# Value steps of a mixture of experts in uneven groups, new rows per stage, and first loads in quarters

## The chip, the cores and the metric

One core of a Trainium2 chip runs the whole program. The metric is the device time of one execution in microseconds (us). The core has five engines with their own instruction streams: TensorE (PE in the profile), VectorE (DVE), ScalarE (ACT), GpSimd (POOL) and SyncE (SP), which meet only by semaphores; 16 DMA engines move data between HBM and the on-chip memory SBUF.

## What is computed

The reference is a decoder trunk of two layers on 512 tokens of width 2048, all in f32:

```python
for i in range(DEPTH):                      # DEPTH = 2
    # i = 0: gated DeltaNet (short convolution, gates b and a, chunked delta rule)
    # i = 1: stick-breaking attention
    mem_o = memory_attention(qm, mem, mem_w_kv[i])
    y = concatenate([mix, mem_o]) @ w_out[i]
    x = layer_norm(DN_ALPHA * x + y, ...)
    f = peer(x, ...)                        # the expert layer
    x = layer_norm(DN_ALPHA * x + f, ...)
# peer, for each token: 32 experts (4 heads, the best 8 of each), and then
h = einsum('td,ted->te', xb, u_tab[eb])     # a "dot" for each expert
act = gelu(h) * gate
f = einsum('te,ted->td', act, v_tab[eb])    # a "value" for each expert
```

The first layer's projection also gives 16 small columns for each token, `b` and `a`, which become the gates of the delta rule.

## The kernel before

The 512 tokens are cut into two halves of 256 (two tiles of 128 tokens). A **unit** is one layer on one half, so there are four: 0 and 1 are the DeltaNet layer, 2 and 3 the attention layer. In each unit TensorE runs through the same stages: `proj` (eight groups of 32 matmuls), `mix` (the delta rule, or attention), `memory`, `out` (the output projection) and `back` (norm, transposes and the queries of tile 0), and then the queries of tile 1. Each group of matmuls fills one of six PSUM banks in turn, in the order of `PLAN`; ACT or DVE empties it. Weights come in chunks of 2 MB (1.5 MB for `out`), issued by SP into the two halves of `W`.

The experts of unit u are worked off **beside the stages of unit u + 1**, mostly on DVE. There are 64 slots for a unit (2 tiles of 32 experts). A slot k has two **rows** of work: a dot (`expert_dot`, L1898: one 1 MB row block of `UR`, gathered from HBM, times `X`, summed up into `hdot`) and a value (`expert_value`, L1922: one gathered 1 MB block of `VR`, times a coefficient, added to the block before it). `UR` and `VR` are rings of three blocks. POOL issues the gathers (L654) in the same order as DVE uses them: a gather into `UR` waits until the dot three before it is done, a gather into `VR` until the value two before it is done, as each value reads the block of the one before. After eight dots ACT makes the Gelu of the eight (`expert_gelu`, L1478) and DVE multiplies by the gates (`expert_coef`, L1909). Before, the order is dot 0 to dot 7, then the coefficient of the group, dot 8, value 0, dot 9, value 1, and so on; the last eight values follow each other without dots.

How many steps come before which bank is set by a table: `ROWS_IN` gives each stage of a unit a number of rows, `HELD_FROM` the step that is reached at the end of `back`, and `STEPS_AT` spreads the rows over the groups of a stage. DVE and ACT call `experts.before(name)` ahead of each bank that they touch, so the bank's own work stands behind those rows. What is left of a unit's experts is done by `between_tiles(u)` (between the routing of tile 0 and that of tile 1; from unit 2 on it is all the rest, with the sum, the norm and `hat`) or, for unit 0's experts, behind the routing of tile 1 of unit 1. `turn_next` on TensorE (L734), which begins the next unit, waits for `hat`.

For the last unit the values are done by TensorE: ACT writes a diagonal matrix of coefficients (L1490), and four matmuls of 512 columns (L1131) add the block of `VR` into four PSUM banks. No stage of another unit runs beside it; this is the **tail**.

The program begins with one load of `XT` (2 MB), one of the first chunk of `W` (2 MB), the small tables and the next chunks. TensorE waits for all of the first and the tables, and then makes `ba` (L745): 32 matmuls with a 128x128 block of `XT` as the stationary operand and 16 columns moving.

## Time and profile before

| what | before |
|---|---|
| median of three runs | 2825.74 us (2822.05 to 2830.43) |
| the profiled execution, its own time | 2835.48 us |
| its span, first to last instruction | 2833.5 us |
| busy: TensorE, DVE, ACT, POOL | 2342.6, 1665.8, 570.8, 732.4 us |
| moved by DMA | 799 MB, 282 GB/s over the span |
| dots on DVE, values on DVE, values on TensorE | 256, 192, 64 |

An idle stretch is given in brackets behind a row, with what ended it. The busy share of an engine is an average over stages with different limits, so each stage is read by itself.

### The profile page before, as it was taken

What the parts mean: (1) busy time and instruction counts of PE and PEld (TensorE: products, weight loads), DVE (VectorE), ACT (ScalarE), POOL (GpSimd) and SP (SyncE); (2) the same over time, 40 slices, a digit from 0 to 9 for tenths busy, and PEclk for the clock granted to TensorE, in tenths of its full rate; (3) what the DMA queues carried; (4) which work ended last, traced back from release to release, by engine and by line L of the source; (5) the groups of instructions that cost most, each with busy time, mean ns of one, the idle gap of its engine ahead of it and who ended that gap; (6) DMA issues with size and microseconds to landing.
All of it is one profiled execution on the core that took longest, in us unless ns stands there. A gap on an engine that the chain in (4) does not pass through costs nothing. (4 is left out here: it accounts for less than half of the span.)

```text
span 2833.5 us, 28952 instructions
## 1 busy us (share of the span) xinstructions
PE 2342.6 (83%) x11684; PEld 1937.6 (68%) x11684; DVE 1665.8 (59%) x2394; ACT 570.8 (20%) x1060; POOL 732.4 (26%) x553
## 2 busy tenths in 40 slices
PE   7999999999678779896998668949997987067788
PEld 7888888888566667795887557948886776023233
DVE  1233321275888875664667777756687668665552
ACT  0422221213222221211023211210342120010101
POOL 1000000011322231301434443113343332434441
PEclk9999999999898889998999879979998998589998
DMA  4421214466876777956999989648999895779996
GB/s 184 151 90 60 90 53 179 155 237 239 340 296 259 268 268 289 393 186 238 376 407 403 390 329 418 259 176 355 401 399 392 319 406 228 271 322 422 379 422 235
DMA packets 93748, 799.38 MB, mean 282 GB/s; under 512 B 10352, under 2 KB 10416, under 8 KB 10544
## 3 DMA queue, kind: packets, MB, share of 16 engines
q0 software_dynamic: 73728, 536.90, 47.7%
q1 hardware_dynamic: 19888, 260.62, 23.5%
q8 instruction: 94, 1.54, 0.2%
q14 instruction: 38, 0.31, 0.0%
HBM read 789.09 MB, written 8.39 MB: 281 GB/s over the span
## 5 line engine op out<-in xcount | busy, mean ns | idle before, releaser
L1898 DVE CUSTOM_DVE_ANT_0 UR<-UR,X 128x2048 f32<-128x2048 f32 x256 | 587.6, 2298 | 300.1 <-DMA UR<-in_peer_u,idx 279.2
L654 POOL DMA_INDIRECT VR<-in_peer_v,idx x256 | 371.4, 1451 | 1180.2 <-DVE VR L1922 954.2
L654 POOL DMA_INDIRECT UR<-in_peer_u,idx x256 | 350.0, 1367 | 888.5 <-DVE gate L1888 578.1
L1922 DVE SCALAR_TENSOR_TENSOR VR<-VR,coef 128x2048 f32<-128x2048 f32 x186 | 437.1, 2350 | 148.2 <-DMA VR<-in_peer_v,idx 139.5
L1131 PE MATMUL acc<-VR,diag 128*128 128x512 f32 x512 | 243.7, 625 | 163.8 <-issue 83.4
L701 PE MATMUL banks<-XT,W 128*128 128x256 f32 x1472 | 325.2, 383 | 3.3 <-ACT XT L1212 3.3
L701 PEld LDWEIGHTS banks<-XT,W 128*128 128x128 f32 x1472 | 281.7, 192 | 45.8 <-issue 7.4
L1131 PEld LDWEIGHTS acc<-VR,diag 128*128 128x128 f32 x512 | 97.6, 199 | 305.3 <-issue 246.8
L709 PE MATMUL banks<-W,MIX 128*128 128x256 f32 x1128 | 258.3, 392 | 30.9 <-DMA W<-in_out_chunks 19.9
L709 PEld LDWEIGHTS banks<-W,MIX 128*128 128x128 f32 x1128 | 221.5, 197 | 67.3 <-issue 35.4
L774 PE MATMUL acc<-XT,W 128*128 128x256 f32 x1024 | 265.9, 407 | 0.0
L774 PEld LDWEIGHTS acc<-XT,W 128*128 128x128 f32 x1024 | 197.6, 202 | 35.2 <-issue 8.6
L1086 PE MATMUL banks<-XT,W 128*128 128x128 f32 x1472 | 171.2, 278 | 6.8 <-DMA W<-in_query_chunks 5.9
L1086 PEld LDWEIGHTS banks<-XT,W 128*128 128x128 f32 x1472 | 168.1, 194 | 10.2 <-issue 8.1
L701 PE MATMUL acc<-XT,W 128*128 128x256 f32 x576 | 127.4, 383 | 2.3 <-ACT XT L1212 2.3
L701 PEld LDWEIGHTS acc<-XT,W 128*128 128x128 f32 x576 | 110.4, 192 | 19.3 <-issue 4.1
L772 PE MATMUL acc<-W,XT 128*128 128x256 f32 x512 | 114.7, 380 | 0.0
L772 PEld LDWEIGHTS acc<-W,XT 128*128 128x128 f32 x512 | 97.0, 191 | 12.8
L1191 ACT ACTIVATE R<-banks 128x512 f32<-128x512 f32 (+1 forms) x53 | 31.2, 588 | 325.0 <-PE banks L701 258.6
L1191 ACT ACTIVATE MIX<-banks 128x256 f32<-128x256 f32 x94 | 36.1, 384 | 298.5 <-PE banks L1086 138.7
L709 PE MATMUL acc<-W,MIX 128*128 128x256 f32 x408 | 89.7, 380 | 2.9 <-DMA W<-in_out_chunks 2.9
L709 PEld LDWEIGHTS acc<-W,MIX 128*128 128x128 f32 x408 | 77.2, 190 | 14.7 <-issue 4.3
(333 smaller groups left out, 2819.4 us busy)
## 6 DMA issues: line engine op xcount, KB each, us to landing
W<-in_gdn_chunks SPq DMA_DIRECT2D x28, 2048.0 KB, 8.8
W<-in_sb_chunks SPq DMA_DIRECT2D x28, 2048.0 KB, 12.0
W<-in_out_chunks SPq DMA_DIRECT2D x32, 1536.0 KB, 10.2
W<-in_query_chunks SPq DMA_DIRECT2D x24, 2048.0 KB, 9.3
W<-in_kv_chunks SPq DMA_DIRECT2D x8, 2048.0 KB, 8.2
X<-in_x SPq DMA_DIRECT2D x3, 2048.0 KB, 11.1
UR<-in_peer_u,idx POOLq DMA_INDIRECT x256, 11.3
VR<-in_peer_v,idx POOLq DMA_INDIRECT x256, 10.1
```

Of the source, the lines that this page charges most:

```text
L654: pool.indirect_dma_start(ring[:, n % RING, :], None, rows, bass.IndirectOffsetOnAxis(idx[:, u % 2, t, s:s + 1], 0)).then_inc(landed[n % R ...
L701: last = pe.matmul(sub(ps, 2)[:, b, :], w[:, k, b * P:b * P + P], src[:, k, :], start=(k == 0), stop=(k == kt - 1))
L709: last = pe.matmul(sub(ps, 2)[:, i, :], src[:, k, t * P:t * P + P], w[:, k, :], start=(k == 0), stop=(k == kt - 1))
L772: last = pe.matmul(ps, a[:, k, cols], w[:, k, :], start=(k == 0), stop=(k == KT - 1))
L774: last = pe.matmul(ps, w[:, k, cols], a[:, k, :], start=(k == 0), stop=(k == KT - 1))
L1086: last = pe.matmul(ps[:, b, :], a[:, k, b * P:b * P + P], xT[:, k, t * P:t * P + P], start=(k == 0), stop=(k == KT - 1))
L1131: last = pe.matmul(acc[:, c, :], a, VR[:, n % RING, 512 * c:512 * c + 512], start=first, stop=(k % SLOTS == SLOTS - 1))
L1191: read(act.activation(dst, src, func, scale=scale), *name)
L1898: dve.tensor_tensor_reduce(a, a, X[:, TU * UNITS[u][1] + k // SLOTS, :], 1.0, 0.0, ALU.mult, ALU.add, hdot[:, gi, k % GROUP:k % GROUP + 1] ...
L1922: dve.scalar_tensor_tensor(out=a, in0=a, scalar=c, in1=VR[:, m % RING, :], op0=ALU.mult, op1=ALU.add).then_inc(v_freed[m % RING], 1)
```

## The change

Six things change. (1) The Gelu groups of a unit are seven of 8 slots and then 4, 2 and 2. (2) The order of dots and values is a table, `ORDER`, of 128 steps, which DVE, ACT, POOL and TensorE all follow: in each group two dots stand ahead of the first value of the group before, and the coefficients are made at that value. (3) `ROWS_IN`, `HELD_FROM`, `BETWEEN_TILES` and `ROUTED_AT` have new numbers, which now count rows of `ORDER`; the places of the norms in the tail are moved with them. (4) The first loads of `XT` and `W` come in four parts each, in turns, and `first_projection` starts on each part as it lands. (5) `ba` is made behind the first projection with `wba` (16 columns) stationary and the 256 columns of `XT` moving, copied out by ACT and turned back by two transposes (`ba_turned`) behind the second projection. (6) ACT has a call more for the steps between the tiles of unit 1.

```diff
+PARTS = 4
...
-    ROWS_IN = ({}, {"proj": 26, "mix": 61, "memory": 5, "out": 22, "back": 5},
-               {"proj": 33, "mix": 50, "memory": 6, "out": 24, "back": 6},
-               {"proj": 28, "mix": 47, "memory": 6, "out": 23, "back": 5})
-    HELD_FROM = (0, 130, 130, 118)
-    BETWEEN_TILES = (8, 130)
-    ROUTED_AT = 26
+    ROWS_IN = ({}, {"proj": 21, "mix": 58, "memory": 4, "out": 19, "back": 8},
+               {"proj": 34, "mix": 45, "memory": 6, "out": 24, "back": 14},
+               {"proj": 28, "mix": 42, "memory": 5, "out": 22, "back": 10})
+    HELD_FROM = (0, 110, 124, 107)
+    BETWEEN_TILES = (4, 115)
+    ROUTED_AT = 20
...
+    SIZES = (8,) * 7 + (4, 2, 2)
+    STARTS = [sum(SIZES[:i]) for i in range(len(SIZES) + 1)]
+    GROUPS = len(SIZES)
+    ORDER, valued = [], 0
+    for g, size in enumerate(SIZES):
+        owed = SIZES[g - 1] if g else 0
+        for i in range(size):
+            ORDER.append(("dot", STARTS[g] + i))
+            upto = STARTS[g] if i == size - 1 else STARTS[g] - owed + owed * i // size
+            while valued < upto:
+                ORDER.append(("value", valued))
+                valued += 1
+    ORDER += [("value", k) for k in range(valued, SLOT_COUNT)]
+    SUM_LAG = 2
+    SUMS_AT = {ORDER.index(("value", SLOTS * (t + 1) - 1)) + SUM_LAG: t for t in range(TU)}
...
+            for i in range(PARTS):
+                part = slice(KT * T // PARTS * i, KT * T // PARTS * (i + 1))
+                sp.dma_start(XT[:, part], xt[:, part]).then_inc(x_turned_landed[i], 16)
+                part = slice(KT * WCOLS // PARTS * i, KT * WCOLS // PARTS * (i + 1))
+                sp.dma_start(W[:, 0, part], first[:, part]).then_inc(first_landed[i] if i < PARTS - 1 else w_landed[0], 16)
...
+            def first_projection():
+
+                ps = sub(group("proj", 0, 0), 2)
+                w = W[:, 0, :].rearrange("p (k c) -> p k c", c=WCOLS)
+                for b in range(2):
+                    for k in range(KT):
+                        if b == 0 and k % (KT // PARTS) == 0:
+                            i = k // (KT // PARTS)
+                            pe.wait_ge(x_turned_landed[i], 16)
+                            pe.wait_ge(first_landed[i] if i < PARTS - 1 else w_landed[0], 16)
...
+                    for k in range(KT):
+                        last = pe.matmul(ps[0:16, 0:T], wba[:, k, :], xT[:, k, :], start=(k == 0), stop=(k == KT - 1))
...
             def expert_step(u, i):
-                k, second = divmod(i, 2)
-                if second:
-                    if 0 <= k - GROUP < SLOT_COUNT:
-                        expert_value(u, k - GROUP)
-                    return
-
-                if k % GROUP == 0 and 0 < k <= SLOT_COUNT:
-                    expert_coef(u, k // GROUP - 1)
-                if k < SLOT_COUNT:
-                    expert_dot(u, k)
-                ended = k - GROUP - LAG
-                if ended > 0 and ended % SLOTS == 0:
-                    expert_sum(u, ended // SLOTS - 1)
+                if i in SUMS_AT:
+                    expert_sum(u, SUMS_AT[i])
+                if i < len(ORDER):
+                    kind, k = ORDER[i]
+                    (expert_dot if kind == "dot" else expert_value)(u, k)
```

How the rows of a table become steps: before, a unit held 130 steps of two per slot, which are 64 dots and 57 values (121 rows), or 118 steps, 59 dots and 51 values (110 rows). After, 110, 124 and 107 steps of `ORDER` are as many rows: 59 dots and 51 values, 64 and 60, 58 and 49. The end of `ORDER` from step 104 on is: dots 56 and 57, values 48 and 49, dot 58, values 50 and 51, dot 59, values 52 to 55, dots 60 and 61, values 56 to 59, dots 62 and 63, values 60 to 63.

TensorE at the very start, before and then after. L745 is `ba`, L701 (after: L771 and L723) the projection, L824 the new `ba`, L830 its transposes:

```order
L745 MATMUL banks<-small_sb,XT 128x16 x32
L701 MATMUL banks<-XT,W 128x256 x96
L701 MATMUL acc<-XT,W 128x256 x32
L794 MATMUL acc<-g,tri_le 128x8
L794 MATMUL acc<-g,tri_gt 128x8
```

```order
L771 MATMUL banks<-XT,W 128x256 x32
L824 MATMUL banks<-XT,small_sb 16x256 x16
L723 MATMUL banks<-XT,W 128x256 x32
L830 MATMUL banks<-ident,R 128x16 x2
L723 MATMUL acc<-XT,W 128x256 x64
```

The 32 short matmuls ahead of the first projection are gone; 16 of 256 columns stand behind it.

DVE at the end of unit 1, from the last row of the routing of tile 1 (`gate`) to the `hat` rows of unit 0's norm, before and then after. The rows on `UR` are dots, those on `VR` values:

```order
L1888 TENSOR_TENSOR gate<-MIX 128x32
L1922 SCALAR_TENSOR_TENSOR VR<-VR,coef 128x2048 x7
L1936 SCALAR_TENSOR_TENSOR X<-X,VR 128x2048
L1943 BN_STATS stats<-X 128x6 x4
L1804 BN_AGGR mv<-stats 128x2 x2
L1788 TENSOR_SCALAR X<-X,mv,rstd 128x1024 x4
```

```order
L1933 TENSOR_TENSOR gate<-MIX 128x32
L1971 SCALAR_TENSOR_TENSOR VR<-VR,coef 128x2048
L1944 ISA UR,hdot<-UR,X 128x2048
L1944 ISA hdot 128x1
L1944 ISA UR,hdot<-UR,X 128x2048
L1944 ISA hdot 128x1
L1956 TENSOR_TENSOR coef<-gel,gate 128x4
L1971 SCALAR_TENSOR_TENSOR VR<-VR,coef 128x2048 x4
L1944 ISA UR,hdot<-UR,X 128x2048
L1944 ISA hdot 128x1
L1944 ISA UR,hdot<-UR,X 128x2048
L1944 ISA hdot 128x1
```

Behind these come two coefficients with two values each, and then the sum. Seven values have become nine values and four dots; a dot and four values more now stand ahead of this routing, between the two tiles.

DVE at the very end, from the last dots to the last sum, before and then after (the values of this unit are on TensorE):

```order
L1898 ISA UR,hdot<-UR,X 128x2048
L1898 ISA hdot 128x1
L1909 TENSOR_TENSOR coef<-gel,gate 128x8
L1936 SCALAR_TENSOR_TENSOR X<-X,acc 128x2048
L1943 BN_STATS stats<-X 128x6 x4
```

```order
L1956 TENSOR_TENSOR coef<-gel,gate 128x4
L1944 ISA UR,hdot<-UR,X 128x2048
L1944 ISA hdot 128x1
L1944 ISA UR,hdot<-UR,X 128x2048
L1944 ISA hdot 128x1
L1956 TENSOR_TENSOR coef<-gel,gate 128x2 x2
L1985 SCALAR_TENSOR_TENSOR X<-X,acc 128x2048
```

The last dot is followed by the coefficients of two and two slots instead of one of eight.

## Rows read from the trace of the kernel before

**Rows 1.** The page, 40 equal slices of the span: busy tenths of TensorE

```profile
PE   7999999999678779896998668949997987067788
```

**Rows 2.** Timeline, start and `ba` of unit 1: start us, us, engine, line, operation

```profile
15.82 13.81 PE L745 MATMUL banks<-small_sb,XT 128*128 128x16 f32 x64 [15.82 <-DMA NV<-in_norms]
29.47 32.71 PE L701 MATMUL banks<-XT,W 128*128 128x256 f32 x140
45.87 0.60 ACT L1191 ACTIVATE R<-banks 128x512 f32<-128x512 f32 x1 [28.72 <-PE banks L701]
59.62 0.60 ACT L1191 ACTIVATE R<-banks 128x512 f32<-128x512 f32 x1 [13.15 <-PE banks L701]
...
607.27 10.52 PE L745 MATMUL acc<-small_sb,XT 128*128 128x16 f32 x64 [1.40 <-ACT XT L1191]
```

**Rows 3.** DMA issues of the first 60 us (size, median us to landing), and SP's timeline

```profile
XT<-in_x_turned SPq DMA_DIRECT2D x1, 2048.0 KB, 7.9
NV<-in_norms SPq DMA_DIRECT2D x1, 64.0 KB, 13.4
...
0.81 0.39 SPq L582 DMA_DIRECT2D XT<-in_x_turned  x1
```

**Rows 4.** Waits of TensorE where a stage or a unit begins, timeline

```profile
750.78 0.66 PE L822 MATMUL banks<-ident,R 128*128 128x128 f32 x2 [15.24 <-issue]
...
1337.38 3.65 PE L734 MATMUL banks<-ident,X 128*128 128x128 f32 x16 [21.68 <-DVE X L1788]
...
1650.59 1.09 PE L1028 MATMUL banks<-ident,XT 128*128 128x128 f32 x4 [32.29 <-DVE XT L1740]
...
1878.11 1.94 PE L734 MATMUL banks<-ident,X 128*128 128x128 f32 x8 [34.03 <-DVE X L1788]
...
2197.35 1.09 PE L1028 MATMUL banks<-ident,XT 128*128 128x128 f32 x4 [20.66 <-DVE XT L1740]
```

**Rows 5.** Stretches: us, busy PE, PEld, DVE, ACT, POOL; PEclk, DMA share, GB/s

```profile
750.00:1041.00 291.00, 227.45 (x1202) 191.71 (x1202) 246.93 (x292) 73.54 (x154) 83.77 (x68) 0.86 0.74 279
...
1466.00:1618.00 152.00, 125.68 (x600) 110.18 (x600) 111.63 (x81) 55.60 (x73) 69.24 (x44) 0.92 0.98 397
```

**Rows 6.** DVE's timeline around the end of unit 1

```profile
1261.21 1.65 DVE L1842 MAX8 MIX<-R 128x8 f32<-128x128 f32 x8 [10.21 <-ACT R L1191]
...
1289.59 4.74 DVE L1922 SCALAR_TENSOR_TENSOR VR<-VR,coef 128x2048 f32<-128x2048 f32 x2
...
1326.14 2.35 DVE L1922 SCALAR_TENSOR_TENSOR VR<-VR,coef 128x2048 f32<-128x2048 f32 x1 [8.17 <-DMA VR<-in_peer_v,idx]
```

**Rows 7.** DVE's timeline in `back` of unit 2 and at its end

```profile
1777.40 2.28 DVE L1898 CUSTOM_DVE_ANT_0 UR<-UR,X 128x2048 f32<-128x2048 f32 x1
...
1794.92 1.22 DVE L1800 TENSOR_TENSOR X<-X,banks 128x1024 f32<-128x1024 f32 x1 [3.47 <-PE banks L1073]
...
1834.86 4.74 DVE L1922 SCALAR_TENSOR_TENSOR VR<-VR,coef 128x2048 f32<-128x2048 f32 x2
...
1866.87 2.35 DVE L1922 SCALAR_TENSOR_TENSOR VR<-VR,coef 128x2048 f32<-128x2048 f32 x1 [0.84 <-DMA VR<-in_peer_v,idx]
```

**Rows 8.** DVE's timeline at the end of unit 3, the last eight values of unit 2

```profile
2404.60 2.35 DVE L1922 SCALAR_TENSOR_TENSOR VR<-VR,coef 128x2048 f32<-128x2048 f32 x1
...
2437.44 2.35 DVE L1922 SCALAR_TENSOR_TENSOR VR<-VR,coef 128x2048 f32<-128x2048 f32 x1 [2.45 <-DMA VR<-in_peer_v,idx]
```

**Rows 9.** TensorE's timeline in the tail

```profile
2665.50 12.33 PE L1131 MATMUL acc<-VR,diag 128*128 128x512 f32 x24 [8.31 <-DVE X L1936]
...
2782.08 31.14 PE L1131 MATMUL acc<-VR,diag 128*128 128x512 f32 x72 [1.27 <-DMA VR<-in_peer_v,idx]
```

**Rows 10.** Stretches of 10 us in the tail, columns as in rows 5

```profile
2650.00:2660.00 10.00, 5.89 (x14) 2.11 (x12) 4.77 (x5) 1.30 (x4) 5.02 (x5) 1.00 1.01 420
...
2670.00:2680.00 10.00, 9.19 (x22) 3.86 (x21) 2.67 (x5) 4.16 (x7) 7.04 (x6) 1.00 0.54 196
...
2780.00:2790.00 10.00, 8.73 (x21) 3.65 (x20) 1.96 (x3) 1.71 (x5) 2.99 (x3) 1.00 0.75 274
```

More of the change, by code:

```diff
@@ L281, in build @@
     STEPS_AT[PLAN["kv", 1, 2]] = (RESIDUAL_WITH_MEMORY - 1, STEPS)
-    NORM_AT = [2 * (15 + 4 * c) for c in range(4)]
-    TILE_NORM_AT = [2 * (GROUP + SLOTS + LAG + 1 + i) for i in (2, 4, 8, 12, 16)]
+    NORM_AT = [24 + 7 * c for c in range(4)]
+    TILE_NORM_AT = [ORDER.index(("value", SLOTS - 1)) + i for i in (5, 9, 16, 23, 30)]
     class Experts:
@@ L1283, in gates @@
             def gates(u):
-                experts.before("ba", u)
+                experts.before("ba_turned", u)
                 act.wait_ge(gate_in, u + 1)
@@ L1462, in queries @@
                 routing_exp(u, 0)
+                if u == RESIDUAL_WITH_MEMORY:
+                    experts.until(u - 1, BETWEEN_TILES[u])
                 query(u, 1, 2)
```

161 lines of the change are left out of this document (87 added, 74 removed).

## The prediction, made before the changed kernel ran

> **What bounds the kernel now.** I read the page first, then the waits of TensorE by stage, then stretches, then DVE's and TensorE's timelines. In the slices TensorE is at nine tenths up to about 640 us [rows 1]: unit 0 has no experts beside it, so whatever is taken from TensorE ahead of it comes off the total. From unit 1 on there are holes. They stand where TensorE waits for DVE, which has rows of experts ahead of what TensorE needs: 15.24 us at the start of `mix` of unit 1, 32.29 and 20.66 us in `memory` of units 2 and 3, and 21.68 and 34.03 us where the next unit waits for `hat` [rows 4]. So the bound changes hands: DVE in `mix` of unit 1 (246.93 us busy of 291, TensorE 227.45), the DMA engines in `mix` of unit 2 (0.98 busy, 397 GB/s, DVE only 111.63 of 152) [rows 5], and in the tail the DMA engines again at 420 GB/s [rows 10].
>
> A third limit stands at each unit's end. The last values have no dots between them, and each should cost DVE 2.35 us. But the seven of unit 1 start at 1289.59 and 1326.14: 36.55 us for six steps, 6.1 us each [rows 6]. The seven of unit 2: 32.0 us for six, 5.3 each [rows 7]. The eight of unit 3: 32.8 for seven, 4.7 each [rows 8]. The ring of three explains it: the gather of value n + 3 goes out when value n + 1 is done, so two values need one gather's landing time and one value. A row moved from the stages into this stretch thus costs more there than it saves.
>
> **Start.** TensorE begins at 15.82 us, when the tables have landed [rows 2]. The first 4 MB in four pairs: 4.74 MB had landed at 2.20 + 13.4 = 15.6 us (the last load goes out 1.39 us behind the first, [rows 3]), so an estimate for the last quarter is 13.5 us, and for the first about 5 us. A matmul of 256 columns takes (59.62 - 45.87) / 32 = 0.43 us [rows 2]. The first output half follows the loads; its last four end at 13.5 + 1.7 = 15.2, the second half of 16 at 22.1, the new `ba` of 16 at 29.0. There the second projection starts, which before started at 45.87. That is 16.8 us, of which 0.8 go to the transposes and their wait: **16 us**. It stays whole if the tables land by 22.1; they stand behind the quarters, and were there at 15.6 when they stood behind the same bytes. The first projection of before took 16.4 us, 2.65 more than the second, which I can't explain; if that is a price of the start it comes again, and 13.4 is the lower end.
>
> The Trainium skill, page "DMA: Bandwidth & Descriptors", section "Anatomy of one DMA", gives each DMA a fixed cost of about 2 us besides its bytes, which speaks against cutting two loads into eight. If it were paid one after the other, six DMAs more would be an estimated 12 us later and the start would give 4. In rows, the last of four loads went out 1.39 us behind the first and landed at nearly the rate of the bytes, so I take it as overlapped.
>
> **Unit 1.** Rows that stand ahead of `memory`: (26 + 61) x 121 / 119 = 88 before, (21 + 58) x 110 / 110 = 79 now. Five of the nine go from `proj`, where the 15.24 us hole is, and `ba` falls from 10.52 to 6.9 us. Five rows are 11.7 us of DVE; **11 us** of the hole and of `ba` together. The other four stand where DVE is 85% busy and hands work to and fro with TensorE: I take 0.8 of 2.33 us for a row, **7.5 us** (ends: 0, if TensorE covers them, and 10). Two rows fewer in `memory` and two in `out`: **3.5 us** (0 to 9).
>
> Against it: between the tiles there are now a dot and four values (none before), behind the routing nine values and four dots (seven values before). DVE had 10.21 us of slack ahead of the second routing [rows 6]. The four values, two of them with gathers that cannot go out early, take about 20 us, so that routing ends some 11 us later; before, it waited for ACT until 1288.9, which covers 8. So the last values start 3 us late. Then nine values, the first two ready: 2.35 x 2 + 7 x 6.1 = 47, and a few us for dots that don't fall into waits: 50, against 38.9 before (1289.59 to 1326.14 and 2.35). **Loss 14 us** (8 to 25). Net for the unit: 22 - 14 = **8 us**.
>
> **Unit 2.** Ahead of `memory` 84 rows become 79 or 80. Here the DMA engines are the limit, a row is 1 MB, at 0.40 MB/us 2.6 us: 5 x 2.5 = **12.5 us**, taken out of the 32.29 us hole (0 if the landing of weights takes it up). `back` gets it: up to the routing of tile 0 there are 15 rows instead of 7, ten of them values, and four values instead of seven behind it. Stretch before: from 1777.40 to the last value's end at 1869.2 [rows 7], 92 us with twelve values. Now fourteen values, two ready, six pairs at 10.6 to 13 us, the routing of 20 us and two norm chunks of 5 us each of which about half falls into the waits: 98 us. **Loss 6 us** (gain of 5 to loss of 20). TensorE waits there for DVE to free its banks, as the first norm chunk, at 1794.92 before, stands behind the rows. Net **6.5 us**.
>
> **Unit 3.** Ahead of `memory` 76 rows become 70: **12 us** of the hole of 20.66. `back` has four rows more (2.5 us late, the rest in DVE's waits), and what is left then of unit 2's experts is 15 values and 6 dots instead of 13 and 5: two values more at 4.7, **9.5 us** [rows 8]. Net **0** (-8 to 10).
>
> **Tail.** At the tile change TensorE waits 8.31 us for the sum [rows 9], which stands behind dot 41; as `v_freed` comes late, the DMA engines fall to 196 GB/s for 10 us [rows 10], some 5.4 us lost. Now the sum stands behind dot 40, right after value 31 is done: **5 us**. At the end, nine blocks are 31.14 us, 3.46 each [rows 9], with the DMA engines at 274 GB/s: eight values behind the last dot. Now four stand behind it, four gathers later: (33.7 - 10) before against four values of 3.46, the first landing 2.5 us behind the dot, is 16.4; 7.3 us less 3.3 for the runs of four values ahead of it, where three buffers let two gathers be under way: **4 us** (0 to 8). The Gelu of the last two is 1 us late and beside two blocks of TensorE. The norms' places fall in the gathers' time.
>
> **Sum.** 16 + 8 + 6.5 + 0 + 9 = 39.5 us from 2835.48, which is 2796. The median is 0.9966 of the profiled execution: **2786 us**. The coefficients two dots later take waits of DVE for ACT away; I count nothing, as most stand where DVE waits for a gather next.
>
> **Rivals.**
> - *Only start and tail count.* The rows taken out of the stages are worth just what the ends cost: 16 + 9 = 25 us, 2801. For it: the holes of 21.68 and 34.03 us show that what leaves a stage meets TensorE again at `hat`. Against: five rows in unit 1 leave ahead of a hole that is TensorE's own.
> - *The ends are cheap.* Four of the moved rows are dots, which fill waits for gathers, and with fewer weight loads near, a value costs 4.7 instead of 6.1 us: unit 1 loses 3, unit 2 nothing, unit 3 5: 40 + 11 + 6 + 5 = 62 us, 2764.
> - *The value chain decides.* Slower than before: the ends cost their upper bounds, 25, 20 and 9.5, and of the gains in the stages only the 11 us at `proj` of unit 1 are left, since TensorE or a weight load covers the others: 16 + 9 + 11 - 54.5 = -18.5, 2844. With my gains in the stages (22 + 12.5 + 12 = 46.5) the ends decide only above 46.5 + 25 = 71.5 us, with half of them above 48; mine cost 14 + 6 + 12 = 32. For it, the 6.1 us a value; against, that one DVE delay covers another, so the bounds don't add up.
> - *The loads in parts come late*, 12 of the 16 us lost because eight loads wait for each other, or because the 2.65 us come again with more: 2798. For it: nothing in the profile shows eight loads in a row; against, the four that it shows overlap [rows 3].
>
> **Chances.** Forecast 0.42, start and tail only 0.22, cheap ends 0.18, late parts 0.1, value chain 0.08. A measurement of this kernel can tell 0.3% (8.5 us) from no change. The range from 2762 to 2812 leaves out the value chain and a little at both ends. Faster by over 0.3%: 0.87; within: 0.05; slower: 0.08.
>
> **What would show it.** The second projection's start at about 29 us instead of 45.87; TensorE's first wait of unit 1's `mix` under 6 us; the waits in `memory` at about 20 and 9 us; the wait for `hat` ahead of unit 2 at 30 us or more, ahead of unit 3 at 35 or more; the tail's wait for the sum under 3 us; under 20 us from the last dot's landing to the last block. It would be wrong if the holes in `memory` stay as they are (the rows weren't what TensorE waited for), or if a value at a unit's end costs much over 6 us.

## The result, and the profile after

| | before | changed |
|---|---|---|
| median of 20 runs each | 2825.3 us (2814.2 to 2834.1) | 2831.2 us (2821.8 to 2839.3) |
| ratio | | 1.0021, 95% interval 1.0011 to 1.0031 |
| the profiled execution, its own time and span | 2835.48, 2833.5 us | 2831.35, 2829.4 us |

No gain: the forecast was 2786 us, and its range (2762 to 2812) doesn't hold the time. The profiled execution of before lay 10 us above its median, that of the changed kernel on its median. The two traces, set side by side, therefore show 4 us less where the medians show 6 us more. These 10 us lie ahead of the tail: every lead over before that is read below at the end of a unit is up to 10 us too large, which the tail's own length is not (373.4 us in this trace, 374.1 in that of the start alone, which has the same tail).

The page of the changed kernel, busy tenths of TensorE, answers to [rows 1]:

```profile
PE   9999989999778889994998498579998981257787
```

The first slices are full now; further on there are still holes, in part in other places.

**The start** (timeline of the changed kernel; start us, us, engine, line, operation), and the sizes and median us to landing of its first loads; these answer to [rows 2, 3]:

```profile
6.76 16.78 PE L771 MATMUL banks<-XT,W 128*128 128x256 f32 x64 [6.76 <-DMA W<-in_gdn_chunks]
23.48 7.08 PE L824 MATMUL banks<-XT,small_sb 128*16 128x256 f32 x32
30.49 14.08 PE L723 MATMUL banks<-XT,W 128*128 128x256 f32 x64
```

```profile
XT<-in_x_turned SPq DMA_DIRECT2D x4, 512.0 KB, 7.0
W<-in_gdn_chunks SPq DMA_DIRECT2D x4, 512.0 KB, 7.8
```

The second projection starts at 30.49 us instead of 45.87: 15.4 us, against 16 forecast.

**The stage waits of TensorE** in the changed kernel, which answer to [rows 4]; the last of them is what is left of the 20.66 us in `memory` of unit 3:

```profile
730.33 2.05 PE L899 MATMUL acc<-X,R 128*128 128x128 f32 x8 [8.22 <-DVE X L1683]
1312.28 1.94 PE L756 MATMUL banks<-ident,X 128*128 128x128 f32 x8 [36.93 <-DVE X L1833]
1611.96 1.08 PE L1073 MATMUL acc<-ident,XT 128*128 128x128 f32 x4 [26.87 <-DVE XT L1785]
1783.58 2.07 PE L1118 MATMUL acc<-NV,ident 64*128 64x256 f32 x4 [16.64 <-DVE X L1845]
1854.07 1.94 PE L756 MATMUL acc<-ident,X 128*128 128x128 f32 x8 [21.91 <-DVE X L1833]
2155.20 0.63 PE L1073 MATMUL acc<-ident,XT 128*128 128x128 f32 x4 [3.75 <-DVE XT L1785]
```

The two stretches of [rows 5], `mix` of unit 1 and of unit 2, in the changed kernel (columns as there):

```profile
720.00:1005.00 285.00, 224.77 (x1186) 190.05 (x1185) 230.79 (x274) 66.50 (x144) 86.11 (x62) 0.84 0.69 266
1440.00:1590.00 150.00, 127.79 (x602) 111.34 (x600) 114.52 (x85) 56.24 (x73) 69.81 (x46) 0.93 0.99 406
```

DVE has less to do in `mix` of unit 1 (230.79 us instead of 246.93), while in unit 2 the DMA engines are as full as before.

**Ends of units.** DVE's timeline of the changed kernel behind the routing of unit 1, then at the ends of units 2 and 3; these answer to [rows 6 to 8]. L1971 is a value, L1985 the sum that follows the last value:

```profile
1251.45 2.35 DVE L1971 SCALAR_TENSOR_TENSOR VR<-VR,coef 128x2048 f32<-128x2048 f32 x1
...
1272.35 4.83 DVE L1971 SCALAR_TENSOR_TENSOR VR<-VR,coef 128x2048 f32<-128x2048 f32 x2 [8.38 <-DMA VR<-in_peer_v,idx]
...
1301.04 2.35 DVE L1971 SCALAR_TENSOR_TENSOR VR<-VR,coef 128x2048 f32<-128x2048 f32 x1 [1.42 <-DMA VR<-in_peer_v,idx]
1303.43 2.29 DVE L1985 SCALAR_TENSOR_TENSOR X<-X,VR 128x2048 f32<-128x2048 f32 x1
...
1840.36 4.83 DVE L1971 SCALAR_TENSOR_TENSOR VR<-VR,coef 128x2048 f32<-128x2048 f32 x2 [9.94 <-DMA VR<-in_peer_v,idx]
...
2410.76 2.35 DVE L1971 SCALAR_TENSOR_TENSOR VR<-VR,coef 128x2048 f32<-128x2048 f32 x1 [0.97 <-DMA VR<-in_peer_v,idx]
2413.15 2.29 DVE L1985 SCALAR_TENSOR_TENSOR X<-X,VR 128x2048 f32<-128x2048 f32 x1
```

In the trace of before the last values of these three stretches end at 1326.14 + 2.35 = 1328.49 us, 1869.22 and 2439.79 [rows 6 to 8]. So the changed kernel is ahead of it by 25.1, 24.0 and 26.7 us. The forecast, summed up to these points, was 16 + 8 = 24, 30.5 and 30.5. That looks near, but it is the slow execution of before that makes it so: the version with the start alone, below, is ahead of the same trace by 23.7, 22.9 and 30.8 us.

**The tail.** TensorE's timeline in the changed kernel, and three 10 us stretches of it; these answer to [rows 9, 10]:

```profile
2499.10 13.00 PE L1176 MATMUL acc<-VR,diag 128*128 128x512 f32 x24 [23.87 <-ACT diag L1534]
2512.03 1.99 PE L1118 MATMUL banks<-NV,ident 64*128 64x256 f32 x8
2521.16 12.22 PE L1176 MATMUL acc<-VR,diag 128*128 128x512 f32 x24 [7.14 <-ACT diag L1534]
...
2651.63 13.54 PE L1176 MATMUL acc<-VR,diag 128*128 128x512 f32 x24 [7.81 <-ACT diag L1534]
...
2771.88 16.58 PE L1176 MATMUL acc<-VR,diag 128*128 128x512 f32 x32 [4.12 <-ACT diag L1534]
2792.64 16.43 PE L1176 MATMUL acc<-VR,diag 128*128 128x512 f32 x32 [4.19 <-ACT diag L1534]
```

```profile
2500.00:2510.00 10.00, 10.00 (x20) 4.35 (x19) 1.18 (x2) 1.14 (x4) 2.81 (x3) 0.80 0.28 96
...
2650.00:2660.00 10.00, 8.37 (x13) 3.63 (x14) 5.91 (x8) 4.45 (x8) 4.07 (x3) 0.62 0.77 294
...
2790.00:2800.00 10.00, 7.36 (x12) 3.23 (x13) 2.30 (x4) 2.25 (x6) 1.41 (x2) 0.66 0.61 256
```

The same of before, behind its own long wait for a diagonal and in its last nine blocks:

```profile
2518.34 5.67 PE L1131 MATMUL acc<-VR,diag 128*128 128x512 f32 x8 [18.91 <-ACT diag L1490]
```

```profile
2520.00:2530.00 10.00, 10.00 (x25) 4.79 (x24) 7.46 (x9) 0.18 (x1) 4.79 (x4) 0.88 0.57 188
...
2790.00:2800.00 10.00, 10.00 (x25) 4.44 (x24) 0.00 (x0) 1.21 (x3) 2.52 (x4) 1.00 0.90 302
```

At the tile change the DMA engines fall to 294 GB/s instead of 196, but in the first ten microseconds behind the long wait they move 96 where before moved 188. The last block ends at 2792.64 + 16.43 = 2809.07 us, before at 2813.22 [rows 9]. The lead of 26.7 us has shrunk to 4.1: between the last value of unit 2 and the last block of the tail the changed kernel takes 396.0 us where before took 373.4. The forecast had this stretch 9 us shorter; it is 22.5 us longer. Three parts make these 22.5 us, cut at the sixth and at the 33rd of the 64 blocks, which both follow a long wait of TensorE in both kernels (2499.10 and 2651.63 us here, 2518.34 and 2665.50 before):

| | before | changed | more |
|---|---|---|---|
| last value of unit 2 to the sixth block | 78.6 us | 86.0 us | 7.4 |
| sixth to 33rd block | 147.2 | 152.5 | 5.4 |
| 33rd block to the end of the last | 147.7 | 157.4 | 9.7 |

The first part is there before a norm chunk is reached. It is the second routing, which starts 63.0 us behind the last value instead of 55.6; first before, then the changed kernel:

```profile
2495.39 1.64 DVE L1842 MAX8 MIX<-R 128x8 f32<-128x128 f32 x8
```

```profile
2476.14 1.64 DVE L1887 MAX8 MIX<-R 128x8 f32<-128x128 f32 x8
```

`ROUTED_AT` of 20 rows in the new order is 15 dots and 5 values; 26 steps of the old one were 13 dots and 5 values. What waits from there on is shown by DVE's waits from 2480 us on, first of before, then of the changed kernel (engine, what it needs, releaser: us in total, times, longest):

```profile
DVE UR L1898 <- DMA UR<-in_peer_u,idx: 129.9, 47, 8.8
...
DVE X L1816 <- PE banks L1073: 3.8, 3, 2.5
```

```profile
DVE UR L1944 <- DMA UR<-in_peer_u,idx: 96.3, 29, 14.7
DVE X L1861 <- PE banks L1118: 40.6, 8, 12.0
DVE UR L1944 <- issue: 20.4, 3, 16.0
```

DVE used to wait for TensorE's norm vectors (`banks`, L1073 before, L1118 now) for 3.8 us in all; now it waits 40.6 us. The dots behind these norm chunks come late, the coefficients with them, and TensorE's waits are more often for ACT's diagonals.

### The profile page after: what moved, and what is told of

It is laid out like the page before. It is cut to its first block and busy times, and to the rows that moved or that the text cites. A ratio compares the mean times of both kernels' runs of the same rounds, so it can differ in the third digit from the quotient of the medians.

```text
span 2829.4 us, 28889 instructions
## 1 busy us (share of the span) xinstructions
PE 2343.6 (83%) x11624; PEld 1928.2 (68%) x11624; DVE 1663.1 (59%) x2402; ACT 569.2 (20%) x1069; POOL 747.6 (26%) x553
## 5 line engine op out<-in xcount | busy, mean ns | idle before, releaser
L676 POOL DMA_INDIRECT VR<-in_peer_v,idx x256 | 381.4, 1490 | 1126.2 <-DVE VR L1971 920.8
L676 POOL DMA_INDIRECT UR<-in_peer_u,idx x256 | 355.2, 1387 | 923.2 <-DVE gate L1933 560.1
L1971 DVE SCALAR_TENSOR_TENSOR VR<-VR,coef 128x2048 f32<-128x2048 f32 x186 | 437.3, 2351 | 194.5 <-DMA VR<-in_peer_v,idx 185.0
L723 PE MATMUL banks<-XT,W 128*128 128x256 f32 x1216 | 267.3, 381 | 5.9 <-ACT XT L1252 2.8
L808 PE MATMUL acc<-XT,W 128*128 128x256 f32 x1024 | 266.4, 407 | 0.0
L723 PEld LDWEIGHTS banks<-XT,W 128*128 128x128 f32 x1216 | 231.6, 191 | 41.4 <-issue 9.0
L731 PE MATMUL banks<-W,MIX 128*128 128x256 f32 x960 | 222.0, 395 | 28.9 <-DMA W<-in_out_chunks 17.8
L731 PEld LDWEIGHTS banks<-W,MIX 128*128 128x128 f32 x960 | 189.7, 199 | 60.9 <-issue 33.9
L808 PEld LDWEIGHTS acc<-XT,W 128*128 128x128 f32 x1024 | 199.4, 204 | 36.4 <-issue 9.6
L723 PE MATMUL acc<-XT,W 128*128 128x256 f32 x768 | 167.9, 380 | 3.3 <-ACT XT L1252 3.3
L1131 PE MATMUL acc<-XT,W 128*128 128x128 f32 x1280 | 151.7, 282 | 16.0 <-DMA W<-in_query_chunks 10.5
L723 PEld LDWEIGHTS acc<-XT,W 128*128 128x128 f32 x768 | 145.7, 190 | 24.9 <-issue 5.8
L1131 PEld LDWEIGHTS acc<-XT,W 128*128 128x128 f32 x1280 | 150.0, 199 | 17.8 <-issue 11.6
L731 PE MATMUL acc<-W,MIX 128*128 128x256 f32 x576 | 126.3, 380 | 2.6 <-DMA W<-in_out_chunks 2.6
L731 PEld LDWEIGHTS acc<-W,MIX 128*128 128x128 f32 x576 | 109.5, 190 | 18.1 <-issue 3.7
```

Of the source, the lines that this page charges most:

```text
L676: pool.indirect_dma_start(ring[:, n % RING, :], None, rows, bass.IndirectOffsetOnAxis(idx[:, u % 2, t, s:s + 1], 0)).then_inc(landed[n % R ...
L723: last = pe.matmul(sub(ps, 2)[:, b, :], w[:, k, b * P:b * P + P], src[:, k, :], start=(k == 0), stop=(k == kt - 1))
L731: last = pe.matmul(sub(ps, 2)[:, i, :], src[:, k, t * P:t * P + P], w[:, k, :], start=(k == 0), stop=(k == kt - 1))
L808: last = pe.matmul(ps, w[:, k, cols], a[:, k, :], start=(k == 0), stop=(k == KT - 1))
L1131: last = pe.matmul(ps[:, b, :], a[:, k, b * P:b * P + P], xT[:, k, t * P:t * P + P], start=(k == 0), stop=(k == KT - 1))
L1971: dve.scalar_tensor_tensor(out=a, in0=a, scalar=c, in1=VR[:, m % RING, :], op0=ALU.mult, op1=ALU.add).then_inc(v_freed[m % RING], 1)
```

## The experiments

Each median is followed by its ratio to before from runs on the same chip. The runs of before beside them had medians of 2823.95 to 2829.7 us. Where two medians come from different chips, the ratios are the better comparison.

### The start alone, and the row numbers alone

The first version is the kernel before with first loads in parts, `first_projection` and the turned `ba`; rows, order and groups are those of before. The second is the changed kernel with the rows of before, counted in steps of the new order:

```
-    ROWS_IN = ({}, {"proj": 21, "mix": 58, ...
+    ROWS_IN = ({}, {"proj": 26, "mix": 61, "memory": 5, "out": 22, "back": 5},
+               {"proj": 33, "mix": 50, "memory": 6, "out": 24, "back": 9},
+               {"proj": 28, "mix": 47, "memory": 6, "out": 23, "back": 5})
+    HELD_FROM = (0, 121, 124, 110)
+    BETWEEN_TILES = (4, 121)
+    ROUTED_AT = 18
```

> The kernel before, with only the quartered first loads, the first projection on them and the turned ba. If the start is worth what the two traces show (the second projection begins at 30.6 us instead of 45.9, unit 1 18 us earlier), and nothing gives it back, the time falls by 14 to 18 us, ratio about 0.994 to 0.995. If unit 1 takes it back, because its DVE rows were the limit there, at most 8 us are left, ratio about 0.997.

> The changed kernel with the number of rows of each stage as before (88 instead of 79 rows ahead of memory in unit 1, and so on; only the back stage of unit 2 has three rows more, so that all its Gelus lie ahead of the next unit; 18 rows ahead of the last routing). Theory 1, the new rows gain in the stages and give it back at the ends: the same time as the changed kernel within 6 us, with unit 3's start at the same place and the long waits in memory back. Rival, the new rows are the gain that pays for a dear new order: 10 to 20 us slower than the changed kernel. Second rival, the rows are the loss: 8 us or more faster than the changed kernel.

Start alone: 2806.4 us, 0.9929 [0.9903, 0.9955], 20 us faster. Old rows in the changed kernel: 2842.6 us, 1.0046 [1.0027, 1.0064], 11 us slower than the changed kernel by the medians, 7 by the ratios. So both were gains, and the rest of the change must cost more than the two give.

With the start alone the sums that follow the last values of units 0 and 2 begin here:

```profile
1304.82 2.29 DVE L1969 SCALAR_TENSOR_TENSOR X<-X,VR 128x2048 f32<-128x2048 f32 x1
...
2409.03 2.29 DVE L1969 SCALAR_TENSOR_TENSOR X<-X,VR 128x2048 f32<-128x2048 f32 x1
```

The changed kernel has them at 1303.43 and 2413.15 us. Its new rows and order thus gained 1.4 us up to the first point and lost 4.1 up to the second.

### The tail in its old order

The changed kernel; for the last unit alone the order of before, groups of eight and the old places of the norms:

```
-                for kind, k in ORDER:
+                for kind, k in (ORDER if u < LAST_UNIT else TAIL_ORDER):
-    NORM_AT = [24 + 7 * c for c in range(4)]
+    NORM_AT = [2 * (15 + 4 * c) for c in range(4)]
-    ROUTED_AT = 20
+    ROUTED_AT = 26
```

> The changed kernel, but the last unit's experts (the tail) in the order and the groups of eight of the kernel before, with the norms where they stood. Theory, the tail is what ate the gain, because in it ScalarE's Gelu and diagonals, the gathers and TensorE wait for each other in the new order: 15 to 22 us faster than the changed kernel, about 2811 us. Rival, the tail is a limit of the DMA engines and only starts later: within 5 us of the changed kernel.

2810.5 us, 0.9939 [0.9915, 0.9963]: 21 us of the loss lie in the tail. What is left is the start with the new rows and the new order in units 1 to 3, and it is no faster than the start alone (2806.4 us, 0.9929). Its DVE waits for TensorE's `banks` only shortly again (same view as above, this kernel):

```profile
DVE X L1880 <- PE banks L1129: 7.4, 3, 3.4
```

### What in the tail costs it

Three edits of the changed kernel, each alone: groups of eight in all units; ACT's Gelu of the tail behind the diagonals that it still owes; TensorE's norm vectors five steps earlier in its queue, DVE's norm chunks where they are.

```
-    SIZES = (8,) * 7 + (4, 2, 2)
+    SIZES = (8,) * 8
```

```
+                    if ON_PE[u] and k == STARTS[GROUP_OF[k]]:
+                        expert_gelu(u, GROUP_OF[k])
-                elif k + 1 == STARTS[GROUP_OF[k] + 1]:
+                elif not ON_PE[u] and k + 1 == STARTS[GROUP_OF[k] + 1]:
```

```
-                experts.until(len(UNITS) - 1, NORM_AT[c])
+                experts.until(len(UNITS) - 1, NORM_AT[c] - 5)
-                experts.until(len(UNITS) - 1, TILE_NORM_AT[c + 1])
+                experts.until(len(UNITS) - 1, TILE_NORM_AT[c + 1] - 5)
```

> The changed kernel with eight groups of eight and no group of 4, 2 and 2, everything else as it is, the new order of dots and values too. If the small groups cost (two dots are gathered behind a run of four values, and DVE waits 14.7 and 16.0 us for them in the tail): 5 to 12 us faster than the changed kernel. If they pay as they should at the end (four values behind the last dot instead of eight): 4 to 10 us slower.

> The changed kernel, but in the tail ScalarE makes the Gelu of a group right ahead of that group's first diagonal, behind the diagonals still owed to the group before (in the changed kernel it stands behind the group's last dot, so one to four diagonals wait for dots). Theory, these waits of TensorE for a diagonal (1.6 us at each full group, 4.1 and 4.2 us at the small ones, and the gathers that they hold up) are a part of the tail's loss: 4 to 9 us faster than the changed kernel. Rival, the gathers set the pace and the waits are only where it is seen: within 2 us.

> The changed kernel, but in the tail TensorE makes the rows of the norms five steps earlier, so that DVE's norm chunks don't wait for TensorE's blocks of values (DVE waits 12.0, 6.3, 5.0, 4.0, 5.4, 2.0 and 5.1 us for them in the changed kernel's trace, 2.5 us at the first in the one before). Theory, with DVE stuck there the dots, the coefficients and so the diagonals come late: 4 to 10 us faster than the changed kernel. Rival, DVE has time enough: within 2 us.

Groups of eight: 2819.7 us, 0.9978 [0.9957, 0.9998]. Gelu later: 2827.9 us, 1.001 [0.9996, 1.0025], 3 us below the changed kernel, which can't be told from either kernel. Norm vectors earlier: 2820.2 us, 0.9978 [0.9966, 0.9991], 11 us below the changed kernel, and of DVE's 40.6 us of waiting for `banks` 1.0 is left:

```profile
DVE UR L1944 <- DMA UR<-in_peer_u,idx: 130.1, 37, 13.8
DVE UR L1944 <- issue: 19.3, 3, 14.8
...
DVE X L1861 <- PE banks L1118: 1.0, 1, 1.0
```

The waits for a gather have grown by 33.8 us in their place (96.3 to 130.1), and 11 us were time.

Then all three at once:

> The changed kernel with three of its edits undone at once: groups of eight, TensorE's norm vectors five steps earlier in the tail, and the Gelu of the tail behind the owed diagonals. If these are separate costs they add up to 11.5 + 11 + 3: about 2805 us. If they are one stall seen three times (each lets the others' wait go): 2815 to 2820.

2808.5 us, 0.9919 [0.9883, 0.9955]: 23 us below the changed kernel against 25.5 for the three added up. Within the scatter they are separate costs. They do not mend all of the tail: groups of eight also act in units 1 to 3, and in this trace the tail still takes 377.8 us, with the second routing 61.9 us behind the last value. No run moved `ROUTED_AT` alone, but in the traces of all versions the routing starts 59 to 63 us behind that value with 15 dots ahead of it, 58.6 with 14, and 52 to 56 with 13, apart from the run whose gathers are held, below. The waits of 16.01 and 14.70 us for single dots, shown further down, are gone as well: "UR <- issue" falls from 20.4 to 4.5 us.

### The new rows on the old order

The start as above and the new row numbers, with order, groups and tail of before. This is the change without its new order:

```
+    ROWS_IN = ({}, {"proj": 21, "mix": 58, "memory": 4, "out": 19, "back": 8},
+               {"proj": 34, "mix": 45, "memory": 6, "out": 24, "back": 14},
+               {"proj": 28, "mix": 42, "memory": 5, "out": 22, "back": 10})
+    HELD_FROM = (0, 118, 136, 115)
+    BETWEEN_TILES = (8, 123)
```

> The kernel before with the new start and the new numbers of rows (110, 124 and 107 rows, 115 between the tiles), but the old order and groups of eight. Theory, rows moved out of the stages come back at the units' ends, at 5 to 6 us a value: within 5 us of the start alone (2806). Rival, the new rows are worth the 11 us that they gave in the new order, or more: 2790 to 2796.

> The version with the start and the new rows on the old order once more, beside the others on one chip: 2789.6 us, ratio to before near 0.988, some 15 us below the one with two in a row, if the new order is a cost of its own.

2789.6 us, 0.9877 [0.9855, 0.9899]; on another chip 2788.7 us, 0.985 [0.9816, 0.9884]. This is the best version of all, and beats both kernels. The rows give some 17 us on top of the start, and the new order with its groups takes away 2831.2 - 2789.6 = 41.6 us.

The sums behind the last values of units 0 and 2 in this version:

```profile
1296.18 2.29 DVE L1969 SCALAR_TENSOR_TENSOR X<-X,VR 128x2048 f32<-128x2048 f32 x1
...
2395.36 2.29 DVE L1969 SCALAR_TENSOR_TENSOR X<-X,VR 128x2048 f32<-128x2048 f32 x1
```

Against the start alone, whose trace is one of a typical execution as are those of this version and of the changed kernel (each within 1 us of its median), this is the gain up to the end of each unit, in us:

| | forecast, without the start | changed kernel | same rows, old order |
|---|---|---|---|
| end of unit 1 | 8 | 1.4 | 8.6 |
| end of unit 2 | 14.5 | 1.1 | 12.9 |
| end of unit 3 | 14.5 | -4.1 | 13.7 |

On the old order the rows are worth what was forecast for them; the new order takes it away. TensorE in this version at the beginning of unit 2, as in [rows 4]:

```profile
1305.04 1.94 PE L745 MATMUL banks<-ident,X 128*128 128x128 f32 x8 [38.83 <-DVE X L1821]
```

The wait for `hat` is about as long as in the changed kernel (36.93 us), and ends 7.2 us earlier. The lead grows from there: the last value of unit 2 is done at 2395.36 us, 17.8 us ahead of the changed kernel. The tail then takes 371.5 us instead of 396.0. So more than half of the 41.6 us is spent in the tail and the rest in units 1 to 3.

### The loads in one part

The changed kernel with `PARTS = 1`:

> The changed kernel with the first two loads whole (one part each), the tables still behind them and the new ba. If the first projection fills the time in which the parts land: the second projection starts 6 to 7 us later (the first output half of 16 matmuls, 6.9 us, no longer lies beside the loads), and the time is 5 to 8 us above the changed kernel. If the eight loads cost a fixed time each: the same time or faster.

2837.0 us, 1.0048 [1.0029, 1.0067], 6 us slower than with four by the medians (the intervals of the two ratios just touch). In its trace TensorE starts later by 7.4 us and the second projection by 6.4:

```profile
14.12 15.84 PE L771 MATMUL banks<-XT,W 128*128 128x256 f32 x64 [14.12 <-DMA W<-in_gdn_chunks]
...
36.91 14.08 PE L723 MATMUL banks<-XT,W 128*128 128x256 f32 x64
```

### Units 1 to 3: the order or the groups

Both versions have the tail of before. In one, units 1 to 3 alternate dot and value strictly, with groups of eight (the cut below); in the other they keep the new order, in which two dots and then two values follow each other once in a group, but with groups of eight.

```
-    ORDER, valued = [], 0
-    for g, size in enumerate(SIZES):
...
+    ORDER = []
+    for k in range(SLOT_COUNT + 8):
+        ORDER += [("dot", k)] if k < SLOT_COUNT else []
+        ORDER += [("value", k - 8)] if k >= 8 else []
```

> The changed kernel with its code and new row numbers, but in all four units strictly a dot, a value, a dot, a value as in the order before, groups of eight, and the tail's old places; only the coefficients of a group still stand one dot later than before (they are made at the group's first value). Theory A, the order of steps and the small groups cost the time in units 1 to 3: about 2790 us, like the version with the start and the new rows on the old order (2789.6). Theory B, the code around the order (the coefficients that come later, ACT's call between the tiles of unit 1) costs it: about 2810, like the changed kernel with only its tail put back (2810.5).

> The changed kernel with its tail put back and groups of eight in all units, so that units 1 to 3 keep only the new order's two dots and two values in a row, once in a group. If the two in a row are what costs (the gather of a value goes out one row ahead of its use, and the dots' gathers stand behind it in POOL's queue): still about 2805 to 2810 us. If the groups of four, two and two at a unit's end cost it: about 2790 to 2795.

> The version with the tail put back and groups of eight once more, beside the version above on the same chip, since the runs of before differed from chip to chip: 2804.7 us, its ratio to before near 0.990.

> The strictly alternating order with groups of eight and the tail put back once more, on the same chip: 2793 us, so that the version above stands against it by less than the scatter between chips.

Alternating: 2793.4 us, 0.9868 [0.9816, 0.992], and 2798.2 us, 0.9901 [0.9877, 0.9926] later on the same chip. With two in a row: 2804.7 us, 0.9903 [0.9868, 0.9938], beside the first of these, and 2800.5 us, 0.9884 [0.9849, 0.992] on another chip. Against the 2810.5 us with new order and small groups, strict alternation with groups of eight is 12 to 17 us faster: theory A of the first expectation holds. The code around the order costs little: the alternating version stands 4 to 9 us above the 2789 us of the rows on the old order, with intervals that overlap. How the 12 to 17 us split into the small groups and the two in a row isn't settled: 6 and 11 us by the first pair of medians, 10 and 2 by the second, and by the ratios the two in a row cost nothing that is clear of the scatter. DVE's waits for its value blocks in the whole program, first with two in a row, then alternating:

```profile
DVE VR L1990 <- DMA VR<-in_peer_v,idx: 181.5, 76, 8.2
```

```profile
DVE VR L1984 <- DMA VR<-in_peer_v,idx: 144.0, 64, 9.1
```

The wait for value blocks is 37.5 us longer with two in a row (17.7 us in the second pair of traces). I had two explanations: the second value's gather goes out two rows ahead of its use instead of three; or POOL, which issues in order, holds the next dots' gathers behind it.

### POOL's order

Only POOL's order of issue is changed, that of the steps is kept. First the changed kernel, with its gathers sorted by when their blocks come free, and the same for the best version:

```
+    AT = {step: i for i, step in enumerate(ORDER)}
+
+    def gathered_at(step):
+        kind, k = step
+        freed = AT.get((kind, k - RING + (kind == "value")), -1)
+        return max(freed, AT[step] - 7)
+    GATHERS = sorted(ORDER, key=gathered_at)
```

> The changed kernel, its steps in the same order on DVE, ACT and TensorE; only POOL issues the gathers in another order, that in which their blocks come free (a dot's behind the dot three before it, a value's behind the value two before it), so that no gather stands in the queue behind one that must still wait. If POOL's queue order is what turned the new order into a loss: 2800 us or less (more than 30 of the 41 us that the new order costs). If the landing of a value's own gather is what is late, as only two blocks ahead of it can be under way: 2820 to 2831.

> The version with the start and the new rows on the old order (2789.6 us), and POOL's gathers issued in the order in which their blocks come free: in this order it puts each dot's gather one place further ahead. If POOL's queue order matters in the old order as well: 2775 to 2785. If not: 2790 within 5.

Both miss, to the other side: 2861.2 us, 1.0106 [1.0046, 1.0166], 30 us slower than the changed kernel, and 2801.0 us, 0.9884 [0.9825, 0.9943]. The latter is 11 us above the best version by the medians of two chips, but its ratio can't be told from that version's 0.9877, so only the gain is ruled out. DVE's waits in it:

```profile
DVE VR L1967 <- DMA VR<-in_peer_v,idx: 267.6, 99, 8.7
DVE UR L1943 <- DMA UR<-in_peer_u,idx: 144.1, 53, 6.6
```

The dots' waits fall from 286.6 us (the best version) to 144.1, those for values rise from 140.0 to 267.6. This fits a dot's gather that goes out earlier and takes DMA time from the value's beside it; no run separates the two transfers.

Then groups of eight with the old tail, POOL's gathers strictly alternating:

> As the version with the tail put back and groups of eight (2804.7 us; its two dots and two values in a row cost some 11 us against the strictly alternating 2793.4), DVE's steps unchanged; only POOL issues the gathers of units 1 to 3 strictly alternating, so that the second of two dots in a row is gathered ahead of the second of two values. If POOL's queue order makes the 11 us (a dot's gather held behind a value's): about 2793. If the look-ahead of the second value makes them (its gather goes out with two rows ahead of its use instead of three, whatever POOL's order): 2803 to 2806; somewhat above that, if a dot's transfer that starts earlier takes bandwidth from the value's.

2979.6 us, 1.0521 [1.0482, 1.056]. My edit put each value's gather one place too far ahead: dot k + 2 then stands in POOL's queue behind value k - 7, whose gather waits for value k - 9, so that only dot k + 1 and one value lie between the dot's gather and its use. DVE's wait for dots is 572.3 us, that for values 68.6. Mended, with one exchange in a group:

> The run with POOL's alternating gathers (2979.6 us) put each value's gather ahead of a dot that DVE does before it can release that gather, so every dot was held; its question is asked again. DVE's steps as with groups of eight and the tail put back (2804.7 and 2800.5 us); POOL's gathers of units 1 to 3 in the same order as DVE's, except once in a group, where the dot behind the two values is gathered ahead of the second of them (dot 15, value 6, dot 16, value 7, dot 17 instead of dot 15, values 6 and 7, dots 16 and 17). If the dots held behind the second value's gather make the 9 to 11 us against the strictly alternating order: about 2793, and DVE's wait for value blocks stays near 181 us with less wait for dots. If the look-ahead of the second value makes them: 2800 to 2806.

2809.1 us, 0.9933 [0.9906, 0.996], beside 2798.2 for the alternating one on the same chip. Freeing the dots' gathers brought nothing back. It doesn't clear POOL's queue either, since the exchange had a price of its own: DVE's wait for value blocks rose to 200.6 us (181.5 and 176.3 without it), while that for dots fell to 245.2 (from 266.3 and 262.1). The look-ahead of the second value fits the waits, but no run lengthened it, as a fourth block of `VR` wasn't tried. So it is argued, not shown.

## Why the prediction was wrong

The forecast was a start of 16 us, 14.5 in units 1 to 3, and 9 in the tail. By the medians the start gave 20 us (2806.4), units 1 to 3 with the new order gained nothing (2810.5, a loss of 4 that the ratios can't tell from none), and the tail lost 21 (2831.2). Two steps failed.

**The first step that failed is the tail**, "5 us" at the tile change and "4 us" at the end. The trace has 22.5 us more there instead of 9 less, and putting the old tail back returned 21 us by the medians. Four things were priced at nothing or as a gain:

- `ROUTED_AT`. The sum has no term for it. 20 rows are two dots more ahead of the second routing, and with the waits for gathers a dot there takes 2.5 to 5 us; the routing and everything behind it is 7.4 us later.
- "The norms' places fall in the gathers' time." They don't. The new places hand DVE a norm chunk before TensorE, behind three blocks of values (13.00 us in the row at 2499.10), has made its vectors: 12.01 and 6.27 us are the first two such waits, and all of them cost 11 us of time. [rows 7] showed such a wait (3.47 us, for TensorE's banks) in `back`, and the part on the change said that the places move. I should have asked what stands ahead of the norm vectors on TensorE. DVE's timeline of the changed kernel, where L1861 is the norm chunk:

```profile
2513.20 1.41 DVE L1861 SCALAR_TENSOR_TENSOR X<-X,mv,banks 128x512 f32<-128x512 f32 x2 [12.01 <-PE banks L1118]
```

- The tile change. The sum did move ahead, but the coefficients of value 32 stand behind the sum, its statistics and dot 41, so TensorE still waits 7.81 us, now for the diagonal. I looked at what the wait named (the sum) and not at what comes next on DVE: the stall changed its name. My sign for it was under 3 us.
- The end. Twice four values in a row stand ahead of two dots in POOL's queue. Their gathers wait for TensorE, and the dots for them. The same timeline at the end:

```profile
2766.54 2.29 DVE L1944 CUSTOM_DVE_ANT_0 UR<-UR,X 128x2048 f32<-128x2048 f32 x1 [14.70 <-DMA UR<-in_peer_u,idx]
...
2787.38 2.29 DVE L1944 CUSTOM_DVE_ANT_0 UR<-UR,X 128x2048 f32<-128x2048 f32 x1 [16.01 <-issue]
```

and POOL's, where L676 is a gather:

```profile
2778.43 0.94 POOL L676 DMA_INDIRECT VR<-in_peer_v,idx  x1 [8.79 <-PE acc L1176]
2779.67 0.94 POOL L676 DMA_INDIRECT UR<-in_peer_u,idx  x1 [0.30 <-issue]
```

The gather of dot 62 goes out at 2779.67, after POOL waited 8.79 us for TensorE. I counted four values less behind the last dot, which is right (19.3 us from its row on DVE to the end of the last block, under the 20 of my sign), but with 3.3 us for the runs ahead of it, where TensorE waits 4.12 and 4.19 us and dots 60 and 62 are late by 14.70 and 16.01 us. The four blocks themselves were taken at 3.46 us each and took 16.43 / 4 = 4.11: behind TensorE's wait of 4.19 us the granted clock is 0.66 from 2790 to 2800 us, where the last nine blocks of before had 1.00. Such a wait is paid a second time, here with 2.6 us.

**Start: right in its mechanism, and a little low.** 15.4 us against 16 in the trace, and 20 us by the medians with the rest of before, 4 more than the forecast. `ba` took 7.08 us against 6.9. The first projection took 16.78 us where the second takes 14.08, the 2.7 us that I couldn't explain before (the last section has what the trace adds). The rule of the Trainium skill (page "DMA: Bandwidth & Descriptors", section "Anatomy of one DMA", which is about DMAs that GpSimd issues, while these loads are SyncE's) would have left an estimated 4 us if its fixed cost came once for each load in turn. With eight loads the kernel was 6 us faster than with two, so the cost, if paid, overlaps.

**The second step that failed is the order inside units 1 to 3**, of which the prediction says "I count nothing". Up to the end of units 1, 2 and 3 the changed kernel is ahead of the start alone by 1.4, 1.1 and -4.1 us, where the terms were 8, 14.5 and 14.5. The rows were priced well: on the old order they gave 8.6, 12.9 and 13.7. What was priced at nothing is the new order with its small groups, and it costs about as much as the rows bring, 17.8 us at the end of unit 3. That the leads over the trace of before (25.1, 24.0 and 26.7 us) lie near the 24, 30.5 and 30.5 of the sum is luck: that execution was 10 us slow.

**Unit 1, single places.** The wait at 15.24 us went (8.22 us is the first now, above the 6 of my sign); the stretch from the routing to the end of the values took 51.9 us (1251.45 to 1301.04 + 2.35), forecast 50 (before 39).

**Units 2 and 3, single places.** Of unit 2's hole 5.4 us went, not 12.5. That of unit 3 went nearly whole (16.9 us, forecast 12). In `back` TensorE has a new wait of 16.64 us for a norm chunk, and the wait for `hat` ahead of unit 3, said to grow, fell from 34.03 to 21.91 us. That ahead of unit 2 grew as said, to 36.93 us.

**What in the order costs it.** The small groups and the two dots and two values in a row cost 12 to 17 us together, by the versions with the old tail; how they share it isn't settled, and "the coefficients two dots later" were not run alone. The forecast of 2786 us is, by accident, near the time of the change without its new order (2789): the rows came out as priced there, the start gave 4 us more, and the tail's 9 us were not in it.

**The rivals.** "The value chain decides" was the nearest by its number (2844), and by its mechanism at most in part: at the units' ends, where I had placed the cost, the rows came out as priced, and values in a row show a clear cost of their own only in the tail, through POOL's queue. Its 0.08 was too low. "Only start and tail count" had units 1 to 3 at nothing, near what they gave, but for another reason: the rows did gain, and the order took it. None of the rivals let the tail lose; the range ended at 2812 since the tail's term had bounds of 0 and 8 and no other side.

## What to carry to other kernels

Change an order of work that four engines follow by asking, for each in-order queue, what now stands ahead of each item there; a wait that is moved away comes back under the name of the next item. Price the order apart from the numbers that go with it: here start and rows were worth 36 us and the order cost 42 us, and only the run that had the one without the other showed both. Convert every row number into the work that it stands for, item by item, when the order that it counts in changes. Set traces against one of a version beside it and near its median, and not against one execution that may lie 10 us off. Give a term of the sum a lower bound below nothing when its own view shows only the wait that goes and not the one that takes its place.

## What the runs showed of the hardware

- Which of two gathers is issued first decided more than I expected. With the same steps and bytes on every engine, POOL's order alone made the changed kernel 30 us slower, and another version 175 us. In the best version it moved the waits more than the time: while the DMA engines are near full (406 GB/s, share 0.99 in `mix` of unit 2 of the changed kernel), 142 us less of waiting for dots came with 128 us more of waiting for values.
- TensorE ran slower behind its waits in the tail: granted clock 0.66 in the ten microseconds that hold a wait of 4.19 us and the blocks behind it, and 4.11 us a block instead of 3.46.
- The first projection is 2.7 us longer than the second (16.78 and 14.08 us) with the loads in four parts, and 1.8 us longer (15.84) with one, when nothing in it waits for a load. The time is lost at its beginning: TensorE does 3 to 5 of these matmuls in a microsecond up to 13 us (up to 18 us with one part), and 6 or 7 from then on. That is near half the rate, as the lower of the clock's two levels (1.2 instead of 2.4 GHz) would give it, but the profile has the granted clock at 1.00 throughout, so this is argued and the cause stays open.
